# The adaLN gate moves from the output weights to the output tiles, and the output projection goes by token block

## The diff under test

The weights are cast to bf16 without the gate, one ACT operation for each chunk, all 16 chunks ahead of the tiles. The loops over token blocks and column groups change places: for each token block a whole 128 x 2048 row block of x is loaded into one buffer, four column groups are multiplied, each tile is multiplied by the gate from PSUM and then added to x, both on DVE, and the whole row block is stored from one buffer.

```diff
-        def wout_chunks(dc):
-            for cc in range(4 * dc, 4 * dc + 4):
...
-                for mh in range(16):
-                    S.op("pool" if mh % 2 == 0 else "dve", lambda e, sl=sl, c0=c0, mh=mh: e.tensor_tensor(
-                        out=wob[:, mh, c0:c0 + 128], in0=stg[sl][:, mh, :], in1=gatebc[:, c0:c0 + 128], op=ALU.mult),
-                        reads=[("stg", sl), "gatebc"], writes=[("wob", dc)])
-
-        xos = [xt[0][:, i * 512:(i + 1) * 512] for i in range(4)]
-        ots = [xt[1][:, i * 512:(i + 1) * 512] for i in range(4)]
+        for cc in range(16):
+            sl = state["stg"] % 2
+            state["stg"] += 1
+            c0 = cc * 128
+            S.dma(lambda e, sl=sl, c0=c0: e.dma_start(out=stg[sl], in_=wout_v[:, :, c0:c0 + 128]), writes=[("stg", sl)])
+            S.op("act", lambda e, sl=sl, c0=c0: e.activation(out=wob[:, :, c0:c0 + 128], in_=stg[sl], func=AF.Identity),
+                 reads=[("stg", sl)], writes=[("wob", cc // 4)])
+        xo = xt[0]
+        ot = xt[1]
         out_toks = []
-        wout_chunks(0)
-        nt = 0
-        for dc in range(4):
-            if dc + 1 < 4:
-                wout_chunks(dc + 1)
-            for tb in range(NB):
...
+        for tb in range(NB):
+            S.dma(lambda e, tb=tb: e.dma_start(out=xo, in_=x_d[tb * 128:(tb + 1) * 128, :]), writes=["xo"])
+            for dc in range(4):
                 pb = next_ps(4, 0)
                 for mh in range(16):
                     S.op("pe", lambda e, tb=tb, dc=dc, mh=mh, pb=pb: e.matmul(
                         out=PS[pb][:, :], lhsT=yT[:, mh, tb * 128:(tb + 1) * 128], rhs=wob[:, mh, dc * 512:(dc + 1) * 512],
                         start=(mh == 0), stop=(mh == 15)),
                         reads=[("yT", tb), ("wob", dc)], writes=[("ps", pb)])
-                S.op("dve", lambda e, sl4=sl4, pb=pb: e.tensor_tensor(
-                    out=ots[sl4], in0=PS[pb][:, :], in1=xos[sl4], op=ALU.add),
-                    reads=[("ps", pb), ("xo", sl4)], writes=[("ot", sl4)])
...
+                S.op("dve", lambda e, dc=dc, pb=pb: e.tensor_tensor(
+                    out=ot[:, dc * 512:(dc + 1) * 512], in0=PS[pb][:, :], in1=gatebc[:, dc * 512:(dc + 1) * 512], op=ALU.mult),
+                    reads=[("ps", pb), "gatebc"], writes=["ot"])
+                S.op("dve", lambda e, dc=dc: e.tensor_tensor(
+                    out=ot[:, dc * 512:(dc + 1) * 512], in0=ot[:, dc * 512:(dc + 1) * 512],
+                    in1=xo[:, dc * 512:(dc + 1) * 512], op=ALU.add),
+                    reads=["ot", "xo"], writes=["ot"])
+            out_toks.append(S.dma(lambda e, tb=tb: e.dma_start(out=out_d[tb * 128:(tb + 1) * 128, :], in_=ot),
+                                  reads=["ot"], writes=[("outd", tb)]))
```

## What the kernel has to compute

```python
    mod = jax.nn.silu(c) @ w_ada + b_ada
    shift, scale, gate = jnp.split(mod, 3, axis=-1)
    h = _rms_norm(x, g_norm) * (1.0 + scale[:, None, :]) + shift[:, None, :]
    proj = h @ w_in
    ...
    ya = _dsa_attention(qa, ka, va, q_idx, k_idx, w_idx, _alibi_slopes(N_HEADS_A))
    yb = _moba_attention(qb, kb, vb, _alibi_slopes(N_HEADS_B))
    ...
    y = jnp.concatenate([ya, yb], axis=-1) @ w_out
    return x + gate[:, None, :] * y
```

## Where the time went without the edit

| what | value |
|---|---|
| time, two runs | 3844.73 and 4077.37 us (median 3961.05) |
| profiled execution: time | 3870.18 us |
| profiled execution: span of its slowest core | 3868.7 us |
| PE busy over the span | 2579.7 us (67%) |
| DVE, ACT, POOL busy over the span | 937.6, 1253.0, 212.3 us |
| output matmuls (L841) | 1024, busy 269.2 us |
| DMA in stage: w_out, 1 MB each | 16, 7.9 us from issue to landing |
| DMA in stage: x tiles, 256 KB each | 64, 4.4 us |
| DMA in stage: stores, 256 KB each | 64, 3.1 us |

### Profiler output for the unedited kernel

The page is one execution under the profiler, slowest core; times in us unless marked ns, Lnnn a source line. Parts: engine busy times, 40 slices in busy tenths (PEclk is TensorE's granted clock), DMA queues, the critical chain, the costliest instruction groups (busy, mean ns, idle before and its releaser), DMA issues.

```text
span 3868.7 us, 44575 instructions; the slowest of 8 cores (3828.7 to 3868.7 us)
## 1 busy us (share of the span) xinstructions
PE 2579.7 (67%) x15188; PEld 1278.2 (33%) x15188; DVE 937.6 (24%) x2166; ACT 1253.0 (32%) x2308; POOL 212.3 (5%) x229
## 2 busy tenths in 40 slices
PE   6862277534326436999999987788777877564465
PEld 2332233111101103554455544444443544221122
DVE  0013301454563562111111112211222122111111
ACT  0014412534326432444444443343334432300000
POOL 0000001000000001000000000000000000201100
PEclk9975588767668667999999998898889988787788
DMA  7742120000000003111111111010101000334433
GB/s 200 220 141 76 66 76 19 1 1 1 1 0 1 1 1 98 36 42 44 43 35 45 35 43 44 23 44 23 44 23 44 23 23 1 74 85 99 94 82 90
DMA packets 255488, 197.10 MB, mean 51 GB/s; under 512 B 7073, under 2 KB 236705, under 8 KB 253217
## 3 DMA queue, kind: packets, MB, share of 16 engines
q1 hardware_dynamic: 255266, 194.24, 18.9%
HBM read 177.45 MB, written 16.78 MB: 50 GB/s over the span
## 4 chain that ended last, share of the span: by engine, by line
PE 55%; issue 13%; DMA 12%; DVE 11%; ACT 7%; POOL 2%; SPq 1%; DVEq 1%; ACTq 0%; POOLq 0%
PE ps L430 21%; PE ps L763 7%; DMA RP<-x 7%; PE ps L715 6%; PE ps L544 4%; PE ps L779 4%; PE ps L530 3%; PE ps L327 3%; PE ps L782 3%; DMA R<-w_ada 3%; ACT hT L398 1%; POOL hT L822 1%; DMA stg<-w_out 1%; DVE hT L403 1%; DVE RP L845 1%
## 5 line engine op out<-in xcount | busy, mean ns | idle before, releaser
L841 PE MATMUL ps<-hT,R 128*128 128x512 bf16 x1024 | 269.2, 424 | 247.0 <-DVE RP L845 204.2
L772 ACT ACTIVATE RT<-ps,small 128x512 bf16<-128x512 f32 (+3 forms) x640 | 384.1, 621 | 139.9 <-PE ps L763 130.9
L430 PE MATMUL ps<-hT,wq 128*128 128x512 bf16 x1536 | 355.6, 391 | 49.0 <-POOL wq L420 43.1
L621 PE MATMUL ps<-cbf_s,wvz 128*128 128x128 bf16 x136 | 19.1, 302 | 434.7 <-DVE small L610 408.9
L715 PE MATMUL ps<-wvz,hT 128*128 128x128 bf16 x4096 | 247.9, 226 | 12.8 <-DVE RP L448 9.6
L715 PEld LDWEIGHTS ps<-wvz,hT 128*128 128x128 bf16 x4096 | 245.6, 102 | 17.1 <-issue 17.1
L430 PE MATMUL ps<-hT,wk 128*128 128x512 bf16 x1088 | 245.9, 379 | 0.0
L779 PE MATMUL ps<-RT,RP 128*128 128x512 bf16 (+3 forms) x640 | 221.7, 346 | 34.8 <-ACT RT L772 21.0
L841 PEld LDWEIGHTS ps<-hT,R 128*128 128x128 bf16 x1024 | 105.5, 107 | 410.5 <-issue 326.3
L800 DVE TENSOR_TENSOR sd<-sd,RP 128x512 f32<-128x512 f32 x64 | 44.3, 692 | 803.9 <-ACT sd L799 803.9
L763 PE MATMUL ps<-cbf_s 128*128 128x512 bf16 (+3 forms) x768 | 235.7, 326 | 0.0
(11 more groups left out here) (113 smaller groups left out, 3135.5 us busy)
## 6 DMA issues: line engine op xcount, KB each, us to landing
stg<-w_in SPq DMA_DIRECT2D x72, 1024.0 KB, 5.5
R<-w_ada SPq DMA_DIRECT2D x24, 2048.0 KB, 10.6
RP<-x SPq DMA_DIRECT2D x16, 1024.0 KB, 4.9
stg<-w_out SPq DMA_DIRECT2D x16, 1024.0 KB, 7.9
RP<-x SPq DMA_DIRECT2D x64, 256.0 KB, 4.4
out<-RP SPq DMA_DIRECT2D x64, 256.0 KB, 3.1
stg<-w_in SPq DMA_DIRECT2D x1, 640.0 KB, 4.1
cbf_s<-cbf SPq DMA_DIRECT2D x1, 416.0 KB, 4.3
```

What stands on the lines that cost most here:

```text
L430: S.op("pe", lambda e, dh=dh: e.matmul(out=PS[pb][:, :], lhsT=wslab[:, dh, :], rhs=hT[:, dh, tc * 512:(tc + 1) * 512], start=(dh == 0), st ...
L772: S.op("act", lambda e, bcol=bcol, slope=slope: e.activation(out=Pt[ps_][:, c0:512], in_=PS[sb_][:, c0:512], func=AF.Exp, bias=biasc[:, bc ...
L841: S.op("pe", lambda e, tb=tb, dc=dc, mh=mh, pb=pb: e.matmul(out=PS[pb][:, :], lhsT=yT[:, mh, tb * 128:(tb + 1) * 128], rhs=wob[:, mh, dc * ...
```

## Measured

Change in run time: -6.1%.

The changed kernel took 3638.28 us (median of 11 runs, 3625.61 at the shortest), beside 3873.38 us for the kernel before (median of 10 runs, 3844.73 at the shortest). The ratio of changed to before is 0.9391, with a 95% interval of 0.9358 to 0.9424: 6.1% faster.

The account below looks back on a forecast made before the run. It took waits around the matrix engine to bind the output stage; 95 us weights, 5 tail, 240 blocks and 6 last store gave 346 against 535, about 190 less, so 3665 us, between 3610 and 3735.

Parts of the forecast that it names:

- sum for the output stage: Output stage: 95 us weights, 5 first block's tail, 240 later blocks, 6 last store; 346 us against 535.
- the term for the blocks: Output stage, 15 blocks after the first: each the larger of 14.8 us and 15 to 17, 225 to 255 us.
- waits around the matrix engine bind: Output stage before the change: about 535 us long, while its 1024 matmuls are busy for 269 us.
- fewer and larger transfers: Loads of x: 64 block loads become 16 of 1 MB; one lands in 4.9 us, a quarter takes 4.4.
- The term for the weights: Loading and casting all w_out chunks with two buffers at the start of the output stage: 80 to 105 us.
- the 8 + 2 that gave the low end: Weights in the output stage: a chunk pair costs about 8 + 2 us, or more with two loads in flight.
- the 0.23 us for a matmul: Output stage: matmuls at L430's pace, 355.6 / 1536 us, so a block's 64 take 14.8 us.
- The way in which it could have ended slower: Output stage: single buffers serialize each block, near 36 us; 670 us in all, total 4000 us; chance of slower 0.02.

## Review

### Why the prediction was right

The main cause of the measured 6.1% is that a load of x no longer has to wait for the tile before it 64 times. In the kernel before, SP's queue held load, store, load, store; a store waited for its tile's add, and the next tile's load stood behind it, so each tile cost a round trip of 5.9 to 6.3 us although its 16 matmuls take about 3.5 us (16 x 212.69 / 976, from the changed kernel). With nothing changed but the order of that queue (each load three tiles ahead of the store), the kernel took 0.9544 of the time before (0.9488 to 0.9601), against 0.9391 for the full change. With the full change but the 64 small tiles put back in the old order, it took 0.9722 (0.9637 to 0.9807): by the first run the round trips are three quarters of the gain, by the second about half. The smaller part is the gating of the weights: moved alone it gave 0.9815 (0.9754 to 0.9876).

- **Direction, size, range.** The prediction said 3665 us, between 3610 and 3735, and 93% for a gain of over 2%. The median is 3638.28 us. Its sum for the output stage was 346 us against 535; 299 us was measured. The sum was 47 us too long, 31 of them in the term for the blocks and 15 in that for the weights, but the time only 27: the prediction subtracted from 3844.73 to 3870.18 us, and the kernel before has a median of 3873.38 over ten runs. That the two misses went opposite ways was luck.
- **What bounds the stage.** It said that waits around the matrix engine bind in the kernel before, since matmuls are busy for 269 us of 535. That was right: with those waits gone, PE runs 212.69 us without a stop after the last weights.
- **Where the gain comes from.** It named the loads of x (49.4% of the chain) and the gating of the weights (14.6%), the right two rows, but took the gain on the loads to lie in fewer and larger transfers. The step that it left out is why they were waited for with four buffers there: the order of the queue. With 256 KB transfers, column groups outside, the gate moved and the queue reordered, the kernel took 0.9329 (0.9280 to 0.9379), no slower than with 1 MB transfers. The Trainium skill (Perfetto Trace Analysis, DMA Optimizations) says: "Larger DMA sizes saturate HBM bandwidth better", and means it for kernels bound by DMA. That was not what counted here: with the queue order alone changed, the small transfers moved 178 GB/s in a stretch where PE was busy for 42.75 of 43 us, and the large ones of the change move some 150.
- **The term for the weights** was 95 us, from 80 to 105; it measured 80.4. Loads of the two buffers overlapped and hardly slowed each other: 7.5 us each, where one at a time had taken 7.9, so a pair of chunks cost about 9.6 us, close to the 8 + 2 that gave the low end.
- **The term for the blocks** was the one mis-sized most: the larger of 14.8 us for PE and 15 to 17 for transfers and vector work, 240 us in all for 15 blocks. A block took 13.95 us (64 matmuls at 212.69 / 976 us), 209 us for 15, and it was PE that set it. Both of its sides were too high. It put store and load landing (8 to 10 us) ahead of all 7 us of vector work; the trace has 7.3 us from a block's store to the first add of the next block, with the first multiply already in it, and then 6.5 us to that block's own store, 13.8 us in all, of which 0.9 is a wait for PE. And the 0.23 us for a matmul, the mean of another group of matmuls of the kernel before, was too slow for this stretch: at a granted clock of 1.00, 187 matmuls took 40.00 us, 0.214 us each.
- **The way in which it could have ended slower**, load, matmuls, vector work and store in series at 36 us for each block, did not come about. DVE does wait in that series, 5 us for the store and 1.8 for x in each block, but the four PSUM banks hold a block's 14 us of matmuls, so PE waited for neither.
- **The gating.** The prediction counted POOL and DVE at the gating as 14.6% of the chain and did not say why it took so long. A pair of traces shows that it was in good part the taking of turns: with the loops changed and the gating kept, the weights took 140.0 us; when the two engines' slices went under two names, so that they no longer waited for each other, 103.5; with one cast for each chunk, 80.4. The times of the two gated kernels, 0.9548 (0.9502 to 0.9594) and 0.9446 (0.9362 to 0.9530), are in the same order but their intervals overlap.

The granted clock followed. In the stage before, it was 0.81 to 0.90 in stretches of 50 us and more where tiles came one by one, and 0.61 to 0.68 where PE stood for weights; in the changed kernel it was 0.94 in the 29 us after the last weights and then 1.00, the 2.4 GHz level, until the last block. The Trainium skill (TensorE: Matmul & The Clock Gate, Loop structure matters more than you think) sets a loop that waits for a DMA ahead of its matmuls against one that keeps them back to back, and has PE go cold in the first; the traces agree, with 0.81 to 0.90 against 1.00. How much of the gain is clock was not measured apart; the matmuls' busy time fell by 39.7 us (269.2 to 229.5), of the 236.5 us that the stage became shorter.

### What to carry to other kernels

Four buffers of x were worth nothing here, because one in-order queue carried both loads and stores. Read the issue times of the queue, and see whether a load stands behind a store that waits for the previous result. Issue loads ahead of the stores by as many tiles as there are buffers less one, or make each round trip cover so much matrix work that the PSUM banks last through it; here the first gave 0.9544, and the second 0.9548 with the gating kept and all weights ahead of the tiles. And where two engines share a job, look whether the names under which their results are recorded make them take turns.

### What the runs showed of the hardware that was not expected

One 1 MB load of w_out did not fill the DMA engines. Before, where the gating let only one be under way at a time (behind the first two), each took 7.9 us, and the stretch moved 127 GB/s with the DMA engines busy for 0.51 of it; in the changed kernel, with the loads of two buffers overlapping, each took 7.5 us, and the stretch moved 220 GB/s with the engines busy for 0.85.

A 128x128 multiply of two f32 operands took DVE 0.29 us when POOL stood still and 0.47 us on average when POOL did the same beside it, while POOL's own slices hardly changed (453 to 464 ns). The first 16 slices of each in the kernel with the loops changed and the slices under two names (start us, us):

```profile
3346.04 9.14 DVE L821 TENSOR_TENSOR hT<-stg,gatebc 128x128 bf16<-128x128 f32 x16 [7.44 <-DMA stg<-w_out]
3346.08 9.55 POOL L821 TENSOR_TENSOR hT<-stg,gatebc 128x128 bf16<-128x128 f32 x16 [176.73 <-DMA stg<-w_out]
```

The Trainium skill (SBUF — State Buffer, SBUF: two separate sides) says that a DVE operation with two SBUF inputs and a GpSimd operation that reads SBUF contend for a shared pair of ports, where the later one "fully blocks". The trace agrees in that DVE was slowed, but not by the whole of POOL's slice: a pair took 0.60 us (9.55 / 16), and 0.29 and 0.45 us one after the other are 0.74. That the ports are what slowed DVE is not shown by any run here.
